# Products of a zero matrix behind each score of the attention stages

## The edit

Behind the scores of each step of each attention stage TensorE multiplies a 128x128 zero matrix with a 128x512 zero matrix (bfloat16) into PSUM bank 7, six times in the first three steps and three times in every later one. That is 42 products in a stage of eight heads and 30 in one of four, 186 in all. Nothing reads their result, and no engine waits for them.

```diff
                     for i in range(H + 3):
                         if i < H:
                             score(i)
+                        keep_busy(pe, 6 if i < 3 else 3)
                         if 0 <= i - 2 < H:
                             turn(i - 2)
                         if i >= 3:
```

## What the kernel has to compute

```python
s = jnp.einsum("bkgqd,bktd->bkgqt", qblk, k).astype(F32) * scale
p = jax.nn.softmax(s, axis=-1).astype(v.dtype)
return jnp.einsum("bkgqt,bktd->bkgqd", p, v)
```

## Where the time went without the edit

| what | value |
|---|---|
| time, median of 3 (lowest, highest) | 3079.76 us (3073.38, 3087.59) |
| profiled execution: time, span | 3069.51 us, 3067.7 us |
| mean granted TensorE clock | 0.955 |
| TensorE matmul busy | 2868.1 us, 93% of the span |
| VectorE busy | 2025.5 us, 66% |
| ScalarE busy | 1507.8 us, 49% |
| HBM | 201 GB/s over the span |

### Profiler output for the unedited kernel

How to read it: one execution, slowest core, us unless ns; L and a number is a source line. 1 busy time by engine, 2 the same in 40 slices (tenths; PEclk the granted TensorE clock), 3 DMA queues, 4 the chain that set the end, 5 groups by cost and what they waited for, 6 DMA issues and landing times. The chain is left out here.

```text
span 3067.7 us, 44294 instructions
## 1 busy us (share of the span) xinstructions
PE 2868.1 (93%) x18156; PEld 2559.2 (83%) x18161; DVE 2025.5 (66%) x2029; ACT 1507.8 (49%) x1439; POOL 29.1 (1%) x39
## 2 busy tenths in 40 slices
PE   6999998699999999999997899999999899999998
PEld 5799997588888888888873677989899787988998
DVE  6555564588888888888876645666555555565554
ACT  3443353476677667667652315443433226443432
POOL 0000000000000000000000010000000000000000
PEclk8899989699999999999997889999999899999999
DMA  6255540499999999999982223444355333443452
GB/s 183 69 179 189 170 138 14 164 369 334 355 353 335 376 333 351 357 335 373 335 314 87 97 86 101 147 151 149 99 181 190 111 112 97 141 148 125 138 181 95
DMA packets 364951, 618.39 MB, mean 202 GB/s; under 512 B 16664, under 2 KB 201078, under 8 KB 363524
## 3 DMA queue, kind: packets, MB, share of 16 engines
q1 hardware_dynamic: 363644, 610.94, 57.4%
q10 hardware_dynamic: 1162, 5.36, 0.4%
HBM read 611.01 MB, written 5.24 MB: 201 GB/s over the span
## 5 line engine op out<-in xcount | busy, mean ns | idle before, releaser
L350 DVE TENSOR_TENSOR slots_low<-slots,w_hi 128x2048 fp32r<-128x2048 f32 x240 | 542.0, 2261 | 400.5 <-ACT w_hi L339 400.2
L339 ACT ACTIVATE w_hi<-slots 128x2048 fp32r<-128x2048 f32 x240 | 451.4, 1884 | 409.2 <-PE ps L892 193.0
L1188 DVE TENSOR_TENSOR slots_low<-slots,w_hi 128x2048 fp32r<-128x2048 f32 x224 | 504.3, 2287 | 65.2 <-ACT w_hi L1139 65.2
L431 PE MATMUL ps<-x_hi,w_hi 128*128 128x256 f32 x1488 | 439.3, 295 | 54.5 <-DVE x_lo L508 27.5
L431 PE MATMUL ps<-x_lo,w_hi 128*128 128x256 f32 x1488 | 432.0, 290 | 0.0
L431 PE MATMUL ps<-x_hi,slots_low 128*128 128x256 f32 x1488 | 431.6, 290 | 0.0
L1139 ACT ACTIVATE w_hi<-slots 128x2048 fp32r<-128x2048 f32 x224 | 416.2, 1909 | 1.2 <-DMA slots<-in_moe_w_up_dram 1.1
L431 PEld LDWEIGHTS ps<-x_hi,w_hi 128*128 128x128 f32 x1488 | 297.4, 200 | 63.9 <-issue 57.1
L1072 PE MATMUL ps<-slots_low,x_hi 128*128 128x512 f32 x896 | 349.5, 390 | 0.0
L431 PEld LDWEIGHTS ps<-x_lo,w_hi 128*128 128x128 f32 x1488 | 297.7, 200 | 0.4
L431 PEld LDWEIGHTS ps<-x_hi,slots_low 128*128 128x128 f32 x1488 | 296.8, 199 | 0.0
(11 more groups left out here) (527 smaller groups left out, 5561.0 us busy)
## 6 DMA issues: line engine op xcount, KB each, us to landing
slots<-in_moe_w_gate_dram SPq DMA_DIRECT2D x112, 1024.0 KB, 5.0
slots<-in_moe_w_up_dram SPq DMA_DIRECT2D x112, 1024.0 KB, 5.0
slots<-in_moe_w_down_dram SPq DMA_DIRECT2D x112, 1024.0 KB, 4.8
slots<-in_mlp_w_dram SPq DMA_DIRECT2D x64, 1024.0 KB, 5.3
slots<-in_w_in_dram SPq DMA_DIRECT2D x54, 1024.0 KB, 5.1
slots<-in_ffn_w_gate_dram SPq DMA_DIRECT2D x14, 1024.0 KB, 4.9
slots<-in_ffn_w_up_dram SPq DMA_DIRECT2D x14, 1024.0 KB, 4.9
slots<-in_ffn_w_down_dram SPq DMA_DIRECT2D x14, 1024.0 KB, 4.8
```

Source lines behind the costliest of these rows:

```text
L339: act.activation(w_hi[:, s.buffer, 0:s.kt * s.cols], slots[:, s.slot, 0:s.kt * s.cols], ACT.Copy).then_inc(w_hi_done, 1)
L350: dve.tensor_tensor(slots_low[:, s.slot, 0:n], slots[:, s.slot, 0:n], w_hi[:, s.buffer, 0:n].bitcast(F32), ALU.subtract).then_inc(w_lo_don ...
L431: mm = pe.matmul(b[:, t * T:(t + 1) * T], w, xx[:, k, :], **flags)
L1188: dve.tensor_tensor(low[i % NS], raw[i % NS], his[i % R].bitcast(F32), ALU.subtract).then_inc(lo_done, 1)
```

## On the chip

Run time went up by 0.62%.

The changed kernel takes 3096.35 us in the median of six executions (3093.54 to 3098.26); the kernel before takes 3077.78 us (3071.9 to 3087.59, six executions). The ratio is 1.0062, with a 95% interval of 1.0046 to 1.0079: slower by 18.6 us.

What follows compares the result with a forecast made beforehand. TensorE was taken to bound the kernel where the change acts: 39 us of added products less 19.5 us of returned clock and idle time is 19.5 us more. Forecast 3098 us, 8 times in 10 between 3081 and 3113 us.

Steps and rivals of the forecast that it cites:

- TensorE bounds the stages: Attention stages: TensorE busy 2.00 of 2.00 us at full clock in three sampled stretches, so queued work mostly lengthens the stage.
- the products cost 39 us at full clock: All five attention stages: 186 added products at 0.21 us each, about 9 us per eight-head and 6 us per four-head stage.
- the causal stage 8 us back: Causal stage: clock rising some six us in gives 6 us back, waits near the stage's end about 2 us.
- the self-attention stages 4.5 and 5 us back: First self-attention: filled wait at 1878 to 1880 us and held clock, about 4.5 us; second, at half clock, about 5 us.
- the cross-attention stages 1 us each: Two four-head cross stages: already at full clock with TensorE full, so only 1 us back in each.
- the growth forecast for them: Five attention stages: 39 us of added products less 19.5 us back, 19.5 us more.
- The way to a faster kernel that the prediction named: All stages: clock rises almost at once, later products fit unrecorded gaps; 20 us paid, 35 back, about 3065 us; faster: 0.07.

## Afterwards

### Why the prediction held in the total and where its steps missed

The main cause: in the attention stages TensorE has next to no slack, so the 186 added products lengthen them by their own time, 0.216 us each at full clock or 40 us, and only about 14 us of that come back in these stages. By an estimate from lengths, clocks and idle times, some 11 us of the return are shorter stretches at half clock and 3.4 us filled waits. So the kernel became 18.6 us slower. The stages grew from 119.2 to 145.3 us. With all products doubled they took 184.9 us, 39.6 us more for the next 186 products, and TensorE was busy in all but 0.05 us of them. With products a quarter as wide at the same places a cross-attention stage grew by 1.3 us instead of 5.9 us. With the products moved to the end of each step the kernel took 3097.48 us instead of 3096.35 us. So the columns that pass through TensorE are what is paid, not instructions and not a later handing on to the other engines.

The Trainium skill, "TensorE: Matmul & The Clock Gate", section "Wait — 56ns, not 53.3ns?", gives 215.7 ns from start to start for 512 columns at the full clock and 426.7 ns at half. The traces agree: six products of the doubled kernel take 1.30 us in a cross-attention stage at full clock (0.217 us each), and five at the start of the causal stage, at half clock, take the 2.13 us from 81.70 to 83.83 us (0.426 us each).

Point by point:

- The prediction said that TensorE bounds the stages and that the products cost 39 us at full clock, 9 us in an eight-head and 6 us in a four-head stage. That held: with all products doubled the second 186 cost 39.6 us, 8.4 to 9.1 us in an eight-head and 6.5 us in a four-head stage.
- It gave the causal stage 8 us back, 6 us through a clock that rises some six us into the stage and 2 us through waits near its end. The full clock came within 84 to 86 us, 7 to 8 us in where it had taken some 19 us, and the stage grew by 2.1 us for about 9.1 us of products: about 7 us came back. Of waits there was less than it said, 1.2 us of idle time in the whole stage (33.41 of 34.60 us busy). With only the products of the first three steps it was 1.7 us shorter than before.
- It gave the self-attention stages 4.5 and 5 us back, through a filled wait and a held clock. This is the term that was mis-sized: both stages grew by 6.1 us for about 9.1 us of products, so 3 us came back in each. For the first of them the forecast took all that there was: 1.67 us lost to the half clock (23.8 us x 0.07) and 2.66 us of idle time, 4.3 us in all. The mechanism is there: in the first one the clock went from 0.93 to 1.00 and TensorE's idle time from 2.7 to 0.4 us. In the second, a second trace of the kernel before had 27.3 us instead of 25.5 us, by which 4.8 us would have come back.
- It gave the cross-attention stages 1 us each and called them at full clock. They grew by 5.9 us for 6.5 us of products, so 0.6 us came back. Their mean clock was 0.90 before, with half clock in their first 3 to 4 us, and 0.93 after.
- So the stages returned about 14 us (16 us against the second trace of the kernel before), not 19.5 us, and the growth forecast for them was too small: 26.1 us in this pair of traces and 23.9 us against the second trace, where 19.5 us were forecast. That the total, 3098 us forecast (the sum itself, 3079.76 + 19.5 us, gives 3099) and 3096.35 us measured, comes so close is in part an offset that the prediction did not have. From the end of the first cross stage to the start of the next attention stage the changed kernel takes 379.5 us (2183.3 to 2562.8) where it took 381.3 us, and from the end of the second to the end of the span 228.7 us where it took 230.3 us: 3.4 us come back behind the stages (4.1 us against the second trace), where the clock no longer falls. That leaves a growth of 22.7 or 19.8 us by the trace taken, where the medians differ by 18.6 us; the two traces of the kernel before differ by 9.4 us outside the attention stages, so what is left was not resolved.
- The way to a faster kernel that the prediction named, products that fit into unrecorded gaps, is ruled out by the doubled kernel, whose second 186 products found no such gaps: they cost 0.213 us each.

### What to carry to other kernels

Before filling an engine's queue to hold its clock, set the price (count times start-to-start time) against what can come back at most in each stage: half of its time at half clock, and its idle time. Here that bound, an estimate from the clocks and busy times, was 19.6 + 5.7 = 25 us in the stages (28 us by a second trace) for a price of 40 us, so no placement of all 186 products could be expected to pay inside them. Such products belong where the clock is low for long, as in the start of the causal stage, and not in stages that already run full at full clock. With 18 products in its first three steps the causal stage was 1.7 us shorter than before (1.2 us against the second trace); a kernel with these alone was not run. And where single executions scatter by 10 us, compare stage lengths and not spans.

### What the runs showed of the hardware that was not expected

The same wait did or did not cost the clock, and the products that ran ahead of it do not settle which. Behind the first cross stage TensorE waits 2.54 us for VectorE in both kernels. The timelines of TensorE there (start, length, line, operands, count, idle time before), the kernel before:

```profile
2168.00 0.55 PE L431 MATMUL ps<-x_hi,w_hi 128*128 128x256 f32 x1 [2.54 <-DVE x_lo L506]
2168.35 0.41 PE L431 MATMUL ps<-x_lo,w_hi 128*128 128x256 f32 x1
```

and the changed one:

```profile
2186.17 0.35 PE L431 MATMUL ps<-x_hi,w_hi 128*128 128x256 f32 x1 [2.54 <-DVE x_lo L506]
2186.37 0.28 PE L431 MATMUL ps<-x_lo,w_hi 128*128 128x256 f32 x1
```

Before, the first product takes 0.55 us and the next start comes 0.35 us later: the clock has fallen (0.50 in 2168 to 2170 us). After, these are 0.35 and 0.20 us, and the clock stays at 1.00. With the products of the later steps alone it stayed at 1.00 too; with those of the first three steps alone it fell to 0.50. Behind the second cross stage, after the same wait of 2.54 us, it fell before and stayed at 1.00 in the changed kernel too, but there it fell with the later steps' products alone (0.50 in 2860 to 2862 us), and also with all products doubled:

```profile
2914.00:2916.00 2.00, 2.00 (x12) 2.00 (x11) 1.50 (x1) 0.47 (x1) 0.00 (x0) 0.50 0.00 0
```

In that kernel the wait had ended at 2911.98 us, and TensorE was busy again, at full clock at first, when the clock fell. So products ahead of a wait do not hold the clock each time; what decides it stays open.

With products of 128 columns instead of 512 (narrow against wide) at the same places, TensorE was hardly idle in the first self-attention stage (28.03 of 28.30 us busy), but the half clock did not end: the mean clock was 0.82, where the kernel before had 0.93 with 2.7 us idle and wide products had 1.00. So busy time in the records alone did not tell which clock was granted: in the causal stage before, TensorE is busy 33.41 of 34.60 us at a mean clock of 0.73. The Trainium skill, "TensorE: Matmul & The Clock Gate", section "Part 1: The HAM clock gate (the "warmup" mystery)", says that "the default state is throttled, and activity releases the throttle". The traces agree for wide products, which brought the causal stage to full clock some 8 us behind its start instead of some 19 us; the narrow ones, in one trace, did not bring the rise forward (some 21 us).
